# Alternating the high-part and low-part matmuls inside the wide pieces of a float32 transformer kernel

## The diff under test

In a wide piece the order of the sixteen matmuls changes. With H for the high part (512 columns) and L for the low part (256 columns) it was HHHHHHHH LLLLLLLL; it becomes HHHH HLHLHLHL LLLL. The matmuls, their operands and their number stay. The wait for the low split moves from behind the eighth H to behind the fourth, and the signal that the high buffer is free now comes with the eighth H behind three L. Each L follows an H on the same PSUM bank in the alternating part.

```diff
--- before.py
+++ after.py
@@ -46,7 +46,7 @@
     ALU, ACT, AX = mybir.AluOpType, mybir.ActivationFunctionType, mybir.AxisListType
 
     LEAD, LEADT = 3, 4
-    NR, NH, NST = 5, 3, 1080
+    NR, NH, NST, LAG = 5, 3, 1080, 4
 
     with ExitStack() as ctx:
         def sb(name, shape, dt=f32):
@@ -1705,20 +1705,21 @@
                     e.wait_ge(*mark)
                 for mark in high:
                     e.wait_ge(*mark)
-                for kk in range(4):
-                    kt = 4 * c + kk
-                    x = both[:, kt, :, :].rearrange("p a n -> p (a n)")
-                    for m in range(2):
-                        w = slice(256 * kk + 128 * m, 256 * kk + 128 * m + 128)
-                        last = mm(b[m][:, :], whi[:, s, w], x, kt == 0, False)
-                last.then_inc(s_hi_used, 1)
-                for mark in low:
-                    e.wait_ge(*mark)
-                for kk in range(4):
-                    kt = 4 * c + kk
-                    for m in range(2):
-                        w = slice(256 * kk + 128 * m, 256 * kk + 128 * m + 128)
-                        last = mm(b[m][:, 0:256], wlo[:, s, w], both[:, kt, 0, :], False, kt == 15)
+                for n in range(8 + LAG):
+                    if n == LAG:
+                        for mark in low:
+                            e.wait_ge(*mark)
+                    if n < 8:
+                        kk, m = n // 2, n % 2
+                        w = slice(128 * n, 128 * n + 128)
+                        x = both[:, 4 * c + kk, :, :].rearrange("p a n -> p (a n)")
+                        high_last = mm(b[m][:, :], whi[:, s, w], x, c == 0 and kk == 0, False)
+                        if n == 7:
+                            high_last.then_inc(s_hi_used, 1)
+                    if n >= LAG:
+                        kk, m = (n - LAG) // 2, (n - LAG) % 2
+                        w = slice(128 * (n - LAG), 128 * (n - LAG) + 128)
+                        last = mm(b[m][:, 0:256], wlo[:, s, w], both[:, 4 * c + kk, 0, :], False, c == 3 and kk == 3)
                 last.then_inc(s_used, 1)
 
             def transpose(srcs, bank, ready):
```

## The program it belongs to

```python
# first block, peer(): T = 256 tokens
q = (xt @ w_q).reshape(T, PEER_HEADS, 2, PEER_DQ // 2)      # peer_w_q, 2048 x 2048
...
u = expert_u[ic]                                            # peer_u, 16384 x 2048
a = jnp.einsum('cd,ced->ce', xc, u, preferred_element_type=jnp.float32)
...
# second block
u = jnp.square(jax.nn.relu(jnp.einsum('bsd,df->bsf', h, w_up[l])))   # w_up, 2048 x 8192
```

## Baseline

| | before |
|---|---|
| median of three runs | 3250.3 us |
| profiled execution, its own time | 3252.63 us |
| its span | 3250.8 us |
| TensorE matmuls | 3198.1 us busy (98%), 16112 instructions |
| TensorE weight loads | 2716.0 us busy (84%), 16112 instructions |
| VectorE, ScalarE | 2096.5 us (64%), 1517.3 us (47%) |
| wide, high part, peer_w_q and peer_u (128x512) | x2304, 577.3 us busy, 1.7 us idle before |
| wide, low part, peer_w_q and peer_u (128x256) | x2304, 321.2 us busy, 0.0 us idle before |
| wide, high part, w_up (128x512) | x1024, 258.1 us busy, 1.8 us idle before |
| wide, low part, w_up (128x256) | x1024, 142.8 us busy, 0.0 us idle before |

### One profiled run, no edit

How to read it: one execution, slowest core, us unless ns; L and a number is a source line. 1 busy time by engine, 2 the same in 40 slices (tenths; PEclk the granted TensorE clock), 3 DMA queues, 4 the chain that set the end, 5 groups by cost and what they waited for, 6 DMA issues and landing times.

```text
span 3250.8 us, 41898 instructions
## 1 busy us (share of the span) xinstructions
PE 3198.1 (98%) x16112; PEld 2716.0 (84%) x16112; DVE 2096.5 (64%) x3062; ACT 1517.3 (47%) x2006; POOL 522.7 (16%) x322
## 2 busy tenths in 40 slices
PE   8899999999999999999999999999999999999998
PEld 7788888888888878888888888888888888888886
DVE  6766588887555576666666565565465655555556
ACT  5645454454444444444444444455444544444443
POOL 0010005777777700000000000000000000000000
PEclk9999999999999999999999999999999999999999
DMA  6457557888888877776666655455555556666664
GB/s 218 150 183 252 181 180 210 215 210 216 214 213 209 217 284 246 249 247 245 241 231 203 203 187 175 162 173 184 189 191 191 180 189 193 188 194 190 190 192 148
DMA packets 220296, 661.03 MB, mean 203 GB/s; under 512 B 56705, under 2 KB 56849, under 8 KB 217537
## 3 DMA queue, kind: packets, MB, share of 16 engines
q1 hardware_dynamic: 170864, 600.81, 56.5%
q0 software_dynamic: 49232, 57.54, 8.6%
HBM read 622.48 MB, written 35.78 MB: 202 GB/s over the span
## 4 chain that ended last, share of the span: by engine, by line
PE 74%; POOL 14%; issue 4%; DVE 4%; DMA 3%; ACT 1%; DVEq 0%; ACTq 0%; SPq 0%; POOLq 0%
PE PS L1650 72%; POOL scr_g L2710 14%; DMA scr_g<-M 2%; PE PS L1728 2%; DVE wlo L2113 1%; ACT whi L1881 1%; DMA M<-scr_g 0%; DVE R L2617 0%; DVE AA L2159 0%; ACT M L1923 0%; DVE M L2518 0%; DMA TMP<-in_key_pos 0%; DMA R<-in_x 0%; ACT Y L1967 0%; DVE BB L2159 0%
## 5 line engine op out<-in xcount | busy, mean ns | idle before, releaser
L2113 DVE TENSOR_TENSOR wlo<-raw,whi 128x1024 fp32r<-128x1024 f32 x1101 | 1339.9, 1223 | 742.5 <-ACT whi L1881 735.8
L1881 ACT ACTIVATE whi<-raw 128x1024 fp32r<-128x1024 f32 x1101 | 1153.6, 1056 | 863.7 <-PE PS L1650 810.8
L1650 PE MATMUL PS<-whi,AA 128*128 128x512 f32 (+1 forms) x2880 | 719.7, 390 | 5.2 <-ACT whi L1881 3.5
L1650 PE MATMUL PS<-whi,BB 128*128 128x512 f32 x2640 | 666.6, 393 | 1.7 <-DVE wlo L2113 1.2
L1650 PEld LDWEIGHTS PS<-whi,AA 128*128 128x128 f32 x2880 | 537.2, 189 | 117.0 <-DVE AA L2525 3.1
L1650 PE MATMUL PS<-BB,whi 128*128 128x512 f32 x2304 | 577.3, 392 | 1.7 <-DVE BB L2159 1.7
L1650 PEld LDWEIGHTS PS<-whi,BB 128*128 128x128 f32 x2640 | 491.2, 188 | 102.2 <-DVE wlo L2113 1.6
L2710 POOL DMA_INDIRECT scr_g<-M x256 | 477.6, 1866 | 379.2 <-DVE M L2490 238.1
L1650 PEld LDWEIGHTS PS<-BB,whi 128*128 128x128 f32 x2304 | 414.4, 189 | 76.0 <-DVE BB L2159 1.9
L1650 PE MATMUL PS<-wlo,AA 128*128 128x512 f32 (+1 forms) x1440 | 389.1, 387 | 0.0
L1650 PE MATMUL PS<-wlo,BB 128*128 128x512 f32 x1320 | 356.4, 389 | 0.5 <-DVE wlo L2113 0.5
(11 more groups left out here) (236 smaller groups left out, 1486.9 us busy)
## 6 DMA issues: line engine op xcount, KB each, us to landing
raw<-in_peer_u SPq DMA_DIRECT2D x256, 512.0 KB
raw<-in_peer_v SPq DMA_DIRECT2D x256, 512.0 KB
raw<-in_w_in SPq DMA_DIRECT2D x160, 512.0 KB
raw<-in_w_up SPq DMA_DIRECT2D x128, 512.0 KB
raw<-in_w_down SPq DMA_DIRECT2D x128, 512.0 KB
raw<-in_w_out SPq DMA_DIRECT2D x64, 512.0 KB
raw<-in_w_in_a SPq DMA_DIRECT2D x32, 512.0 KB
scr_g<-M POOLq DMA_DIRECT2D x8, 2048.0 KB, 32.0
```

Source lines behind the costliest of these rows:

```text
L1650: return e.matmul(outp, l, r, start=start, stop=stop)
L1881: e.activation(whi[:, n % NH, :], raw[:, n % NR, :], ACT.Copy).then_inc(s_hi, 1)
L2113: e.tensor_tensor(wlo[:, n % NH, :], raw[:, n % NR, :], bf(whi[:, n % NH, :]), ALU.subtract).then_inc(s_lo, 1)
```

## Measured

The edit hardly moved the run time (+0.24%).

The changed kernel takes 3257.36 us (median of 12 runs, 3256.32 to 3262.24) against 3251.47 us (12 runs, 3247.75 to 3253.59). The ratio is 1.0024, with a 95% interval of 1.0016 to 1.0032: about 6 us slower. The profiled execution took 3259.02 us; its span is 3257.2 us, 6.4 us more than before, at a mean granted clock of 0.995 against 0.994.

The account below looks back on a forecast made before the run. The prediction took TensorE, busy for all of 100 us at full clock, to bound the wide stretches. It expected 0 us from hiding loads better and slack for wait and signal, and gave 3249.5 us, range 3240 to 3272.

Parts of the forecast that it names:

- What bounds the stretch: Wide stretches: TensorE is busy for all of 100 us at full clock; only the distance between its starts moves the end.
- The new order's cost, put at nothing: Wide pieces: loads and matmuls keep their number, one load behind every low matmul; hiding loads better brings 0 us.
- two side cases: Some 20 ns per wide piece: returned by high matmuls between low ones, or paid at each change of width.
- The other side, slower: Wide pieces: each change of width costs 20 ns, three more per piece add 25 us, 3275 us; slower by over 0.2%: 0.27.
- The faster way: Wide pieces: high matmuls between low ones let loads catch up, up to 8 us faster; faster by over 0.2%: 0.28.
- The moved wait and signal: Wide pieces: high buffer's signal about 0.36 us later, low split's wait about 0.9 us earlier; both fall into slack.
- The likeliest case: Whole kernel: time within 0.2% of the kernel before, chance 0.45.

## Looking back

### Why the prediction's range held and its sum did not

**The main cause.** TensorE pays for mixing widths: its wide matmuls stand further apart behind narrow ones. A wide piece has eight matmuls of 512 columns and eight of 256, and the changed order goes from narrow to wide four times in a piece instead of once. A piece became 20 ns longer in 348 of 400 places (2.793 to 2.813 us in 342 of them) and 7 ns shorter in 44, together 6.7 us; the span grew by 6.4 us, while in the middle of peer_u TensorE stayed 100% busy at a granted clock of 1.00. With the same alternation but all matmuls 512 columns wide (one execution, twenty pieces) the piece took 3.627 us, exactly sixteen times the 226.7 ns of one, so the mix of widths makes the cost and not the switch between high and low weights. Why TensorE spaces its matmuls so stays open.

**What bounds the stretch: right.** The prediction said that only the distance between TensorE's own starts can move the end. The idle time ahead of the wide matmuls is 1.7 us before and after.

**The new order's cost, put at nothing: the step that failed.** The prediction's sum set the cost of the new order to 0 us, since every low-part matmul still hides one weight load and the order doesn't change the number of loads. It had no term for the changes of width, although it had found 20 ns per piece over the matmuls' own cost, and left these to two side cases. The runs put another 20 ns per piece in that place. The count of loads is right, but a load that is barely hidden isn't what costs: with the low part widened to 320 columns its matmuls follow each other every 147 ns, 35 ns more than matmuls of 128 columns (112 ns), and a piece in the old order still took 3.007 us over matmuls worth 2.987 us, in the new order 3.023 us.

The Trainium skill (TensorE: Matmul & The Clock Gate, section LDWEIGHTS) puts a load at P / 1.2 ns, 107 ns for 128 columns; the 112 ns between matmuls of 128 columns come near it. Its section Back-to-back issue gap gives N / 2.4 + 2.5 ns for the isolated gap of a matmul with N columns at full clock, 216 ns for 512 columns; here, with a load for each, they stand 227 ns apart. A sum by that formula would be the same in any order; here the order counts.

**The other side, slower: right in kind, too large.** As the strongest other way the prediction named that each change of width costs the 20 ns: 3 more changes x 20 ns x 416 pieces = 25 us, 3275 us. That changes of width cost is what came, and "slower by over 0.2%" had a chance of 0.27. A fixed price for each is not: three added changes cost 20 ns together, a third of the term. Orders with 1, 2, 4 and 7 changes gave 2.793, 2.800, 2.813 and 2.820 us: the first change, behind eight narrow matmuls, leaves 20 ns, each added one up to four 7 ns, and those beyond about 2 ns.

**The faster way: shorter pieces came, but seldom.** The prediction gave 0.28 to wide matmuls between the narrow ones taking the 20 ns back, up to 8 us. In 44 of the 400 pieces the new order is 7 ns shorter than the old one; they save 0.3 us. That they come from loads catching up, as the prediction had it, is not shown. They stand in two whole blocks: at 403 us forty-eight matmuls of 128 columns end one of them, and behind these the pieces take 2.813 us. What puts TensorE into the one or the other pattern stays open, and it means that the number of changes alone doesn't give the period.

**The moved wait and signal: right.** With these moved and the matmuls in their old order the kernel took 3251.96 us against 3252.06 us. The PSUM banks don't make the cost either: with high and low part kept on different banks in the alternating stretch the time was 3260.41 us, again slower than 3252.06 us, and the piece again 2.813 us.

**The time.** 3249.5 us was given as the likeliest with a range of 3240 to 3272 us; it is 3257.36 us. The likeliest case, within 0.2%, didn't come: the kernel is 0.24% slower (0.16% to 0.32%), where the middle of the forecast leaned a little to the faster side. The range held by its breadth and not by a term of the sum; the 3275 us of the slower side stood outside it.

### What to carry to other kernels

Where TensorE is full, compare the period of a repeated unit with the sum of its matmuls, each taken from a run of its own width; what is left over is where to look for a cost of the changes between them. Keep matmuls of one width together: here three more changes from 256 to 512 columns cost 20 ns in most of 416 pieces, enough to lose 6 us, and waits with slack are no reason to mix. Don't multiply a leftover that one change shows by the number of changes; run two counts of it.

### What the runs showed of the hardware that was not expected

- A run of narrow matmuls is paid for afterwards, in the wide ones behind it. A repeated order has as many changes from wide to narrow as back, so the periods can't tell which way costs; the places of the longer distances can. In the trace before, the first wide piece behind a block of 512-column matmuls alone has its eight high-part matmuls in 1.81 us, the next one, behind eight of 256 columns, in 1.84 us. The eight low-part matmuls take 0.95 us in the first, no more than 8 x 120 ns:

```profile
2664.51 1.98 PE L1650 MATMUL PS<-AA,whi 128*128 128x512 f32 x8
2666.32 1.11 PE L1650 MATMUL PS<-AA,wlo 128*128 128x256 f32 x8
2667.27 2.00 PE L1650 MATMUL PS<-AA,whi 128*128 128x512 f32 x8
2669.11 1.12 PE L1650 MATMUL PS<-AA,wlo 128*128 128x256 f32 x8
```

- The same sixteen instructions settle into one of two periods, 2.787 or 2.813 us, and keep it for a whole block of pieces. In the changed kernel, around the forty-eight matmuls of 128 columns that start between 403.87 and 409.06 us, by the first five high-part matmuls of a piece:

```profile
381.57 1.32 PE L1650 MATMUL PS<-BB,whi 128*128 128x512 f32 x5
...
401.08 1.32 PE L1650 MATMUL PS<-BB,whi 128*128 128x512 f32 x5
...
412.03 1.32 PE L1650 MATMUL PS<-BB,whi 128*128 128x512 f32 x5
...
434.53 1.32 PE L1650 MATMUL PS<-BB,whi 128*128 128x512 f32 x5
```

Seven pieces ahead take 19.51 us (2.787 us each), eight behind take 22.50 us (2.813 us each).
